# Moving a scan's early preparation and three output-projection tiles behind the last product of the phase before

## The chip, the cores and the metric

One Trainium2 chip. The same program runs on its 8 cores, each on its own share of the tokens; the cores do not talk to each other. The metric is the device time of the slowest core in microseconds, so a step counts when it is on the path of the core that ends last.

## What is computed

One encoder layer. From the normed input one projection gives q, k, v for a neighbourhood attention, and z, x, B, C and dt for a bidirectional state-space mixer. Both halves are joined by one output projection, added to the input, and followed by a normed gated feed-forward part. Cut to what matters here:

```python
xBC = silu(depthwise_conv(xBC, conv_w, conv_b))          # 5 taps, centred
dt_f = softplus(dt_f_raw + dt_bias_f); A_f = -exp(A_log_f)   # the same for the backward direction
y = ssd_scan(xs, dt_f, A_f, Bh, Ch) + flip(ssd_scan(flip(xs), flip(dt_b), A_b, flip(Bh), flip(Ch))) + D_skip * xs
    # inside: a_cs = cumsum(dt * A); L = exp(a_cs[l] - a_cs[s]) where l >= s, else 0
    # y_diag = (C.B * L) @ (x * dt);  y_off = C * exp(a_cs) @ state
g = y * silu(z); g = g * rsqrt(mean(g * g, per group) + eps) * ssm_norm_w
x = x + concatenate([att, g]) @ w_out
h2 = rmsnorm(x, norm2_w)
return x + (silu(h2 @ w_gate) * (h2 @ w_up)) @ w_down
```

## The kernel before

Each core owns 342 tokens (OWN), handled as three chunks of 114 (CH), and 128 model columns are one tile. All products are exact to about fp32: an operand is split into a rounded part (hi) and the rest (lo), and `split_products` (lines 81 to 87) does hi by hi, lo by hi and hi by lo, three TensorE instructions into one PSUM bank. ScalarE casts the hi part, VectorE or GpSimd subtracts to get the lo part.

The program is five phases, each a block of five hand-written instruction streams, one per engine, ordered by semaphores. Between phases all semaphores of the phase are cleared and all engines meet at a barrier (line 78), so no engine starts a phase before the slowest one has ended the last.

1. `project_phase` and `attention_phase` leave z and the attention output (`mix`, tiles 0 to 3).
2. `ring_phase` (line 882) goes over six blocks of 342 tokens, the core's own block last. For every block TensorE projects dt and six tiles (x, B; in the last block two more, for C), VectorE scales a tile by the norm (`scale_out`, L1199), ScalarE does the first tap and VectorE four more (`taps`, L1207); the block before is turned, weighted and summed into the running state (`turn`, `add_up`, `add_state`, L1262). At its end VectorE does `scale_out` of tile 7, `taps` of tile 6, `add_state`, `taps` of tile 7, and ScalarE two silus over `conv` (L1176). SyncE loads the constants at its start (L1055, L1057; everyone waits for all of them), then weights and inputs.
3. `scan_phase` (line 1506) is the scan over the core's own block. SyncE first loads constants (upto, ones, ident, d_skip, gain: L1652, L1655), then four of the eight 512 KB pieces of w_out (L1657), the residual x1 and norm2; the other four pieces follow as slots come free. Its start: split of B and C (L1786, L1788), products C by B (`products`), kept in `cb` through masks (`mask`, L1746); `sum_decays` (L1860, L1864) adds up the decays a within and over chunks, VectorE negates them (`neg_cs`, L1793) and makes `minus` (L1797), TensorE turns them (L1870), ScalarE and VectorE split them into `cs` (L1714, L1799); GpSimd makes `tri` and `unit`, splits the attention output (L1835) and the first w_out piece (L1645).
   Then 16 pairs (head, direction), two to each of eight steps p. For a pair n: `spread_cs` (L1894) broadcasts the decay sums over partitions; `exps_beyond` on ScalarE (L1675, L1678) makes `grown` and the part of the weights `m` beyond the chunk; `forbid` (L1901) adds a large negative triangle, `exps_within` (L1685) makes the part of `m` inside chunks; GpSimd makes `c_grown` (L1849); VectorE multiplies `m` by `cb` (`weights`, L1763); `weigh` (L1911, L1917) does the products into y. `exps_beyond(n + 2)` stands ahead of `exps_within(n)` and waits for `c_grown` of pair n. In every step from p = 1 on one tile of the attention's half of the output projection runs (`project_attention`, twelve instructions, one PSUM bank), and VectorE adds it to x1 (`add_out`, L1768). At the end the outputs are gated, squared (`add_squares`, L1939), normed and split.
4. `output_phase` (line 1982): the scans' half of the output projection, the norm, then up and gate tiles and the down projection. Weight pieces go through four slots. In the down part SyncE stores each finished output tile in the order of the loads (L2072, L2076).

ScalarE's order at the scan's start, before:

```python
act.preload_act_table_set(LOG_EXP)                     # exponential table
mix_high(ATT)
w_high(0)
act.wait_ge(cs_turned, 1)
act.wait_ge(zeroed, 2)
act.copy(cs[0:H2], ps[0:H2, SP[0], 0:OWN]).then_inc(cs_hi_done, 1)
act.wait_ge(neg_cs_done, 1)
exps_beyond(0)
exps_beyond(1)
```

## Time and profile before

| | us |
|---|---|
| median of 3 runs | 791.83 |
| lowest and highest run | 790.21, 797.01 |
| the profiled execution | 790.67 |
| its span (core 7, the slowest) | 788.8 |
| spans of the 8 cores | 773.7 to 788.8 |
| TensorE busy | 700.8 (89%) |
| VectorE, ScalarE, GpSimd busy | 443.7, 355.9, 181.5 |

The span goes from the first to the last instruction of the slowest core. A profile row gives the start in us from the span's start, the time busy, the engine and its line in the kernel, the operation, what it writes and reads, and in brackets how long the engine was idle before and what ended that. PE is TensorE's products, PEld its weight loads, DVE VectorE, ACT ScalarE, POOL GpSimd, SPq SyncE's queue. PEclk is the clock granted to TensorE as a share of 2.4 GHz. Rows of one line are merged ("x3"), and rows of an engine overlap by some 0.1 us, since one starts before the last has drained.

### The profile page before, as it was taken

What the parts mean: (1) busy time and instruction counts of PE and PEld (TensorE: products, weight loads), DVE (VectorE), ACT (ScalarE), POOL (GpSimd) and SP (SyncE); (2) the same over time, 40 slices, a digit from 0 to 9 for tenths busy, and PEclk for the clock granted to TensorE, in tenths of its full rate; (3) what the DMA queues carried; (4) which work ended last, traced back from release to release, by engine and by line L of the source; (5) the groups of instructions that cost most, each with busy time, mean ns of one, the idle gap of its engine ahead of it and who ended that gap; (6) DMA issues with size and microseconds to landing.
All of it is one profiled execution on the core that took longest, in us unless ns stands there. A gap on an engine that the chain in (4) does not pass through costs nothing. (4 is left out here: it accounts for less than half of the span.)

```text
span 788.8 us, 11201 instructions; the slowest of 8 cores (773.7 to 788.8 us)
## 1 busy us (share of the span) xinstructions
PE 700.8 (89%) x4325; PEld 642.5 (81%) x4325; DVE 443.7 (56%) x766; ACT 355.9 (45%) x595; POOL 181.5 (23%) x167
## 2 busy tenths in 40 slices
PE   2888889977779799999997489899999999999986
PEld 2887677755569799999997367689999999999886
DVE  4667231155548786877968667666455554533131
ACT  5574452155634455544453377464433334322120
POOL 0010011014425464754540443000110111100000
PEclk9999799989989899999999569999999999999999
DMA  8821020055245020100000601135444444424642
GB/s 231 258 84 51 27 81 1 1 160 184 90 152 200 22 73 1 73 1 1 1 2 0 228 27 56 59 127 164 134 158 133 135 143 131 141 61 131 132 123 66
DMA packets 27229, 75.80 MB, mean 96 GB/s; under 512 B 4002, under 2 KB 10374, under 8 KB 26536
## 3 DMA queue, kind: packets, MB, share of 16 engines
q1 hardware_dynamic: 27176, 75.08, 31.4%
q8 instruction: 35, 0.57, 0.3%
q14 instruction: 18, 0.15, 0.1%
HBM read 73.66 MB, written 1.40 MB: 95 GB/s over the span
## 5 line engine op out<-in xcount | busy, mean ns | idle before, releaser
L2144 DVE TENSOR_TENSOR first_w_lo<-first_w_raw,first_w_hi 128x1024 fp32r<-128x1024 f32 (+1 forms) x52 | 61.9, 1194 | 96.8 <-ACT first_w_hi L2097 96.8
L1207 DVE SCALAR_TENSOR_TENSOR conv<-r_ps,r_conv_w,conv 128x342 f32<-128x342 f32 x152 | 86.6, 572 | 7.7 <-ACT conv L1106 3.7
L85 PE MATMUL f_ps<-f_x_hi,first_w_hi 128*128 128x342 f32 x264 | 84.7, 321 | 0.0
L86 PE MATMUL f_ps<-f_x_lo,first_w_hi 128*128 128x342 f32 x264 | 84.5, 320 | 0.0
L87 PE MATMUL f_ps<-f_x_hi,first_w_lo 128*128 128x342 f32 x264 | 83.9, 318 | 0.0
L2097 ACT CAST first_w_hi<-first_w_raw 128x1024 fp32r<-128x1024 f32 (+1 forms) x52 | 52.8, 1018 | 62.2 <-DMA first_w_raw<-w_down_dram 38.9
L2212 POOL TENSOR_TENSOR f_hid_lo<-mix,f_hid_hi 128x342 fp32r<-128x342 f32 x22 | 20.3, 924 | 172.1 <-ACT f_hid_hi L2112 172.1
L86 PEld LDWEIGHTS f_ps<-f_x_lo,first_w_hi 128*128 128x128 f32 x264 | 50.0, 189 | 0.1
L87 PEld LDWEIGHTS f_ps<-f_x_hi,first_w_lo 128*128 128x128 f32 x264 | 49.8, 189 | 0.0
L85 PEld LDWEIGHTS f_ps<-f_x_hi,first_w_hi 128*128 128x128 f32 x264 | 49.6, 188 | 0.1
L85 PE MATMUL f_ps<-f_hid_hi,first_w_hi 128*128 128x342 f32 x132 | 43.3, 328 | 5.5 <-DVE first_w_lo L2144 5.5
L1106 ACT ACTIVATE conv<-r_ps,r_conv_b,r_conv_w 128x342 f32<-128x342 f32 x38 | 24.3, 640 | 42.5 <-DVE r_ps L1199 42.3
L86 PE MATMUL f_ps<-f_hid_lo,first_w_hi 128*128 128x342 f32 x132 | 42.9, 325 | 0.0
L87 PE MATMUL f_ps<-f_hid_hi,first_w_lo 128*128 128x342 f32 x132 | 42.7, 323 | 0.0
L2144 DVE TENSOR_TENSOR l_w_lo<-l_w_raw,l_w_hi 128x1024 fp32r<-128x1024 f32 (+1 forms) x18 | 21.5, 1195 | 36.1 <-ACT l_w_hi L2097 36.0
L1199 DVE TENSOR_TENSOR r_ps<-r_ps,r_rstd 128x346 f32<-128x346 f32 x38 | 19.8, 521 | 27.5 <-PE r_ps L87 27.5
L2097 ACT CAST l_w_hi<-l_w_raw 128x1024 fp32r<-128x1024 f32 (+1 forms) x18 | 18.5, 1027 | 37.1 <-PE f_ps L87 19.6
L85 PE MATMUL p_ps<-first_x_hi,first_w_hi 128*128 128x342 f32 x64 | 22.6, 352 | 13.9 <-DVE first_w_lo L405 13.9
L405 DVE TENSOR_TENSOR first_w_lo<-first_w_raw,first_w_hi 128x1024 fp32r<-128x1024 f32 x16 | 19.4, 1220 | 25.1 <-ACT first_w_hi L305 25.1
L2112 ACT CAST f_hid_hi<-mix 128x342 fp32r<-128x342 f32 x22 | 10.5, 479 | 50.0 <-DVE mix L2172 50.0
L85 PEld LDWEIGHTS f_ps<-f_hid_hi,first_w_hi 128*128 128x128 f32 x132 | 25.4, 192 | 6.3 <-DVE first_w_lo L2144 6.3
L85 PE MATMUL r_ps<-r_x_hi_odd,first_w_hi 128*128 128x346 f32 x88 | 30.4, 345 | 0.0
(320 smaller groups left out, 2128.3 us busy)
## 6 DMA issues: line engine op xcount, KB each, us to landing
first_w_raw<-w_up_dram SPq DMA_DIRECT2D x33, 512.0 KB, 3.6
first_w_raw<-w_pre_dram SPq DMA_DIRECT2D x16, 512.0 KB, 5.4
first_w_raw<-w_down_dram SPq DMA_DIRECT2D x12, 512.0 KB, 6.3
l_w_raw<-w_up_dram SPq DMA_DIRECT2D x11, 512.0 KB, 3.6
a_bias<-bias_dram SPq DMA_DIRECT2D x20, 262.7 KB
r_x_odd<-x_ring_dram SPq DMA_DIRECT2D x3, 1384.0 KB, 6.2
first_w_raw<-w_ssm_dram SPq DMA_DIRECT2D x8, 512.0 KB, 7.2
first_w_raw<-w_out_dram SPq DMA_DIRECT2D x6, 512.0 KB, 4.5
```

Source lines behind the costliest of these rows:

```text
L85: pe.matmul(out, w_hi, x_hi, start=first, stop=False, skip_group_check=shared)
L86: pe.matmul(out, w_hi, x_lo, start=False, stop=False, skip_group_check=shared)
L87: return pe.matmul(out, w_lo, x_hi, start=False, stop=last, skip_group_check=shared)
L405: dve.tensor_tensor(w_lo[:, r], w_raw[:, r], w_hi[:, r].bitcast(F32), ALU.subtract).then_inc(w_lo_done, 1)
L1106: act.activation(conv[:, j], conv_bank(i, j)[:, 0:OWN], ACT.Identity, scale=conv_w[:, j, 0:1], bias=conv_b[:, j:j + 1]).then_inc(tap0_done, 1)
L1199: dve.tensor_tensor(x, x, rstd[:, i % 2], ALU.mult).then_inc(scaled, 1)
L1207: dve.scalar_tensor_tensor(conv[:, j], conv_bank(i, j)[:, k:k + OWN], conv_w[:, j, k:k + 1], conv[:, j], ALU.mult, ALU.add).then_inc(tap_s ...
L2097: act.copy(w_hi[r][:, 0:width(n)], w_raw[r][:, 0:width(n)]).then_inc(w_hi_done, 1)
L2112: act.copy(hid_hi[:, f], hid[:, f % 2]).then_inc(hid_hi_done, 1)
L2144: dve.tensor_tensor(w_lo[r][:, c], w_raw[r][:, c], w_hi[r][:, c].bitcast(F32), ALU.subtract).then_inc(w_lo_done, 1)
L2212: pool.tensor_tensor(hid_lo[:, f], hid[:, f % 2], hid_hi[:, f].bitcast(F32), ALU.subtract).then_inc(hid_lo_done, 1)
```

## The change

In the ring's last block:

- SyncE also loads d_skip and gain with the constants at the ring's start. Behind the last ring load it loads the first two w_out pieces into slots of `w_raw`, and x1 into the space of the first x.
- TensorE does `sum_own_decays` ahead of tile 6's projection and `turn_cs` behind it, and behind tile 7's the attention's output tiles 0, 1 and 2.
- VectorE negates the sums and makes `minus` ahead of `scale_out` of tile 6; `add_state` and the taps of tile 6 now stand ahead of `scale_out` of tile 7; `cs_low` follows it; at the end it adds tiles 0 and 1.
- ScalarE casts the attention output and the two w_out pieces, and makes the hi part of `cs`.
- GpSimd makes tri, unit and the closed triangle (into `after`), zeroes cs and minus, and does the three lo parts.

The scan phase loses all of that, and the constants ones, ident, d_skip and gain are kept from the ring; upto is no longer loaded. The masks on the products C by B go: five plain copies for each group in place of ten masked products (what is outside the triangle is zero in m). The attention tiles 3 to 7 are done before the first step and in steps 1, 3, 4 and 6. Of w_out four pieces are loaded at its start (2, 3, 4 and 6). The phases share one PSUM tensor.

```diff
@@ ring_phase, SyncE
+                              (conv_b, cols["conv_b"]), (side, sides), (join, consts["join"]), (d_skip, rows["d_skip"]),
+                              (gain, ssm_gain)):
...
+            for n, seen in enumerate((TILES - FIRST_W, TILES - FIRST_W + 1)):
+                sp.wait_ge(w_lo_done, seen)
+                sp.dma_start(w_raw[:, OUT_RAW[n]], w_out[n]).then_inc(out_loaded[n], 16)
+            sp.wait_ge(sq_done, LAST)
+            sp.wait_ge(x_lo_done, 2 * (LAST - 1))
+            sp.dma_start(x1, x_ring[LAST][:, :, HALO:HALO + OWN]).then_inc(x1_loaded, 16)
+            sp.wait_ge(x1_loaded, 16)
@@ ring_phase, ScalarE
+            def out_high(n):
+                act.wait_ge(out_loaded[n], 16)
+                act.wait_ge(projected, proj_at(LAST, 1 + OUT_W[n]))
+                act.copy(w_hi[OUT_W[n]], w_raw[:, OUT_RAW[n]]).then_inc(out_hi_done, 1)
+
+            def cs_high():
+                act.wait_ge(cs_turned, 1)
+                act.wait_ge(zeroed, 1)
+                act.copy(cs[0:H2], ps[0:H2, SS, 0:OWN]).then_inc(cs_hi_done, 1)
...
+                    if i == LAST and c == 2:
+                        act.wait_ge(projected, PER * LAST)
+                        act.copy(x_hi[0][:, 0:ATT_TILES, 0:OWN], mix[:, 0:ATT_TILES]).then_inc(mix_hi_done, 1)
                 for j in range(4, tiles(i)):
                     if i == LAST and j == OWN_TILES - 1:
+                        cs_high()
                         act.preload_act_table(ACT.Silu)
                     tap0(i, j)
+                    if i == LAST and j in (5, 6):
+                        out_high(j - 5)
@@ ring_phase, VectorE
+            def negate_cs():
+                dve.wait_ge(own_summed, 1)
+                dve.tensor_scalar(neg_cs[0:CH], dt_tok, -1.0, None, ALU.mult).then_inc(neg_cs_done, 1)
+                dve.wait_ge(zeroed, 2)
+                for at in (0, LOW):
+                    dve.tensor_scalar(minus[at:at + H2], ident[at:at + H2, at:at + H2], -1.0, None, ALU.mult).then_inc(minus_made, 1)
+
+            def cs_low():
+                dve.wait_ge(cs_hi_done, 1)
+                dve.tensor_tensor(cs[LOW:LOW + H2], ps[0:H2, SS, 0:OWN], cs[0:H2].bitcast(F32), ALU.subtract).then_inc(cs_lo_done, 1)
...
-                for j in range(1 + NCH, tiles(i)):
+                for j in range(1 + NCH, tiles(i) if i < LAST else OWN_TILES - 1):
+                    if i == LAST and j == OWN_TILES - 2:
+                        negate_cs()
                     scale_out(i, j)
                     taps(i, j - 1)
...
             add_state(LAST - 1)
+            taps(LAST, OWN_TILES - 2)
+            scale_out(LAST, OWN_TILES - 1)
+            cs_low()
             taps(LAST, OWN_TILES - 1)
+            for o in range(OUT_RING - 1):
+                dve.wait_ge(out_done, o + 1)
+                dve.wait_ge(x1_loaded, 16)
+                dve.tensor_tensor(x1[:, o], ps[:, OUT_BANKS[o], 0:OWN], x1[:, o], ALU.add).then_inc(out_added, 1)
@@ ring_phase, GpSimd
+                if i == LAST:
+                    pool.tensor_scalar(tri[0:CH], after[0:CH], -FORBIDDEN, None, ALU.mult).then_inc(tri_made, 1)
+                    pool.tensor_copy(unit[:], ident[:]).then_inc(tri_made, 1)
+                    pool.wait_ge(exponents, LAST)
+                    pool.wait_ge(tri_made, 2)
+                    pool.tensor_scalar(after[0:CH], after[0:CH], -1.0, 1.0, ALU.mult, ALU.add).then_inc(upto_made, 1)
+                    pool.wait_ge(dt_turned, BLOCKS)
+                    pool.memset(cs[:].bitcast(F32), 0.0).then_inc(zeroed, 1)
+                    pool.memset(minus[:].bitcast(F32), 0.0).then_inc(zeroed, 1)
+                    pool.wait_ge(mix_hi_done, 1)
+                    pool.tensor_tensor(x_lo[0][:, 0:ATT_TILES, 0:OWN], mix[:, 0:ATT_TILES], x_hi[0][:, 0:ATT_TILES, 0:OWN].bitcast(F32),
+                                       ALU.subtract).then_inc(mix_lo_done, 1)
+                    for n in range(2):
+                        pool.wait_ge(out_hi_done, n + 1)
+                        pool.tensor_tensor(w_lo[OUT_W[n]], w_raw[:, OUT_RAW[n]], w_hi[OUT_W[n]].bitcast(F32), ALU.subtract) \
+                            .then_inc(out_lo_done, 1)
@@ ring_phase, TensorE
+            def project_attention(o):
+                pe.wait_ge(out_lo_done, o // OUT_STEP + 1)
+                pe.wait_ge(mix_lo_done, 1)
+                pe.wait_ge(xw_made, NCH * LAST)
+                pe.wait_ge(cs_lo_done, 1) if o == OUT_RING - 1 else pe.wait_ge(b_lo_done, NCH * LAST)
...
+                if i == LAST:
+                    sum_own_decays()
                 for t in range(TILES + 1, tiles(i) + 1):
                     project(i, t)
+                    if t == TILES + 1:
+                        turn_cs()
+            for o in range(OUT_RING):
+                project_attention(o)
@@ scan_phase
+    OUT_AT = {1: 4, 3: 5, 4: 6, 6: 7}
+    ADD_AT = {4: 4, 8: 5, 10: 6, 14: 7}
+    SPLITS = ((2, 1), (3, 3), (4, 0), (5, 1))
+    FIRST_SLOT = (None, 2, 1, 3)
+    HIGH_AT, LOW_AT = {2: 1, 4: 2, 9: 3}, {3: 1, 5: 2, 10: 3}
@@ scan_phase, SyncE
+            for n, r in SPLITS[:3]:
+                sp.dma_start(w_raw[r], w_out[n]).then_inc(w_loaded[r], 16)
+            sp.dma_start(w_raw[2], w_out[6]).then_inc(w_loaded[2], 16)
@@ scan_phase, ScalarE
             act.preload_act_table_set(LOG_EXP)
...
             exps_beyond(0)
             exps_beyond(1)
+            w_high(0)
@@ scan_phase, VectorE
+            split_bc(0)
+            add_out(OUT_RING - 1)
             for c in range(NCH):
                 weigh_x(0, c)
-            dve.wait_ge(cb_out, 5 * 2)
+            for sc in range(NCH):
+                keep_products(0, sc)
+            add_out(OUT_RING)
+            split_bc(1)
+            dve.wait_ge(cb_out, 5)
@@ scan_phase, TensorE
             for n in range(AHEAD - 1):
                 spread_cs(n)
+            turn_x(0)
+            for sc in range(NCH):
+                products(0, sc)
+            project_attention(OUT_RING)
+            forbid(0)
+            forbid(1)
             pe.wait_ge(xdt_done, 2 * NCH)
+            pe.wait_ge(out_added, 2)
             turn_x(1)
             spread_cs(AHEAD - 1)
```

## Rows read from the trace of the kernel before

**Rows 1.** Stretches of core 7: length, busy time of each engine, granted clock, DMA share, GB/s.

```profile
385.00:428.20 43.20, 43.20 (x287) 41.77 (x285) 34.08 (x79) 17.47 (x27) 11.54 (x15) 1.00 0.00 1
428.20:438.40 10.20, 0.01 (x1) 0.00 (x0) 7.81 (x15) 4.87 (x5) 0.80 (x2) 0.65 0.00 0
438.40:462.10 23.70, 15.19 (x55) 11.35 (x57) 14.77 (x30) 11.53 (x33) 12.15 (x11) 0.50 0.54 190
462.10:500.20 38.10, 37.49 (x307) 29.56 (x304) 27.57 (x45) 25.39 (x78) 12.09 (x11) 0.96 0.14 43
500.20:507.30 7.10, 3.47 (x16) 2.44 (x16) 3.99 (x8) 3.13 (x6) 1.66 (x1) 1.00 0.00 0
...
530.00:702.00 172.00, 172.00 (x1096) 172.00 (x1095) 88.78 (x113) 69.61 (x94) 20.32 (x22) 1.00 0.45 137
```

**Rows 2.** Timeline at the scan's start, SyncE and TensorE: start, us, instruction [idle before].

```profile
436.72 0.29 SPq L1652 DMA_DIRECT2D s_upto<-upto_dram  x1
...
443.34 0.58 PE L1860 MATMUL s_ps<-a,s_upto 114*114 114x24 f32 x2 [2.84 <-DMA l_ones<-ones_dram]
...
445.67 0.61 PE L85 MATMUL s_ps<-s_bc_hi 128*114 128x342 f32 x1
...
451.10 1.19 PE L1894 MATMUL s_ps<-s_cs,s_minus 128*128 128x342 f32 x3 [2.40 <-DVE s_cs L1799]
```

**Rows 3.** Page and timelines: the chain to the scan's first weighing, all engines.

```profile
first_w_raw<-w_out_dram SPq DMA_DIRECT2D x6, 512.0 KB, 4.5
...
439.57 1.37 SPq L1657 DMA_DIRECT2D first_w_raw<-w_out_dram  x3
...
444.95 1.05 ACT L1704 CAST first_w_hi<-first_w_raw 128x1024 fp32r<-128x1024 f32 x1 [5.59 <-DMA first_w_raw<-w_out_dram]
...
448.06 2.33 POOL L1645 TENSOR_TENSOR first_w_lo<-first_w_raw,first_w_hi 128x1024 fp32r<-128x1024 f32 x1
...
451.82 0.46 ACT L1675 ACTIVATE s_grown<-s_ps 128x342 f32<-128x342 f32 x1 [3.93 <-PE s_ps L1894]
...
455.92 0.85 ACT L1685 ACTIVATE s_m<-s_ps,s_neg_cs 114x114 f32<-114x114 f32 x3 [1.19 <-PE s_ps L1901]
456.65 1.05 ACT L1704 CAST first_w_hi<-first_w_raw 128x1024 fp32r<-128x1024 f32 x1
...
456.86 0.87 DVE L1763 TENSOR_TENSOR s_m<-s_m,s_cb 114x684 f32<-114x684 f32 x1 [3.13 <-issue]
...
458.14 0.79 POOL L1849 TENSOR_TENSOR s_c_grown<-s_grown,conv 128x342 f32<-128x342 f32 x1 [3.00 <-ACT s_grown L1675]
...
462.08 2.50 PE L1917 MATMUL s_ps<-s_m,s_xdt 114*64 114x114 f32 x20
```

**Rows 4.** Timeline of VectorE: the two instructions that make minus.

```profile
445.98 4.43 DVE L1797 TENSOR_SCALAR s_minus<-s_ident 16x16 fp32r<-16x16 f32 x2
```

**Rows 5.** Timeline of TensorE in the scan's body: an attention tile, and the last step.

```profile
476.52 0.32 PE L85 MATMUL s_ps<-first_x_hi,first_w_hi 128*128 128x342 f32 x1
...
478.50 0.80 PE L1911 MATMUL s_ps<-s_c_grown,state 128*64 128x342 f32 x4
...
495.12 0.84 PE L1939 MATMUL s_ps<-s_sq,l_ones 128*128 128x342 f32 x2
```

**Rows 6.** Timelines of VectorE and ScalarE at the ring's end.

```profile
424.43 0.53 DVE L1199 TENSOR_TENSOR r_ps<-r_ps,r_rstd 128x346 f32<-128x346 f32 x1 [0.71 <-PE r_ps L87]
...
428.24 0.53 DVE L1199 TENSOR_TENSOR r_ps<-r_ps,r_rstd 128x346 f32<-128x346 f32 x1 [0.99 <-PE r_ps L87]
...
434.73 0.77 ACT L1176 ACTIVATE conv<-conv 128x684 f32<-128x684 f32 x1 [3.49 <-DVE conv L1207]
```

**Rows 7.** Timelines of SyncE and TensorE at the ring's start.

```profile
226.37 0.42 SPq L1057 DMA_DIRECT2D r_a_log<-a_log_dram  x1
...
230.66 1.52 PE L1395 MATMUL r_ps<-r_ssum,r_ones 128*128 128x346 f32 x2 [2.84 <-DMA r_a_log<-a_log_dram]
```

**Rows 8.** Chain that ended last: a load of the last stage.

```profile
706.42 8.24 DMA first_w_raw<-w_down_dram
```

308 lines of the change are left out of this document (135 added, 173 removed).

## The prediction

> **What bounds the kernel now.** I began with the busy time by stretch [rows 1]. TensorE is what the ring and the feed-forward phase are bound by (the ring's last stretches and 172 us of the feed-forward phase show it busy throughout), and between them lies the place that the change touches. From the ring's last product at 428.2 to the scan's first at 438.4 it does nothing, and its granted clock falls (0.65 on average); up to 462.1 it runs at 0.50, the lower of its two levels (1.2 GHz). From 462.1 to 500.2 it is busy 37.49 of 38.10 us, the first of them still at the lower level. Then come 7.1 us in which the normed outputs are made and the phase is closed. So the time to win is the 25.4 us between the scan's first instruction, 436.72, and the first product over the weights m at 462.08 [rows 2, 3], and the question in the timelines was who ends that stretch. It is a chain of small things: constants that land late, so that the decay sums start at 443.34 and take until 445.67 at half clock; then the sign and split of the sums, with two 16x16 instructions on VectorE that take 4.43 us [rows 4]; the first spread product at 451.10 [rows 2]; ScalarE's exponentials from 451.82 and, after the forbidden products, 455.92 [rows 3].
>
> **The start of the scan.** Sums, their negation, turn and split, tri, unit and minus are made in the ring now, the constants stay in place, and x1 and the first output weights are there. What is left in front of the first weighing? Count from the scan's first instruction. ScalarE loads its table (some 1.3) and makes two sets of exponentials "beyond", 0.97 each (three of them from 451.82 to 454.73, where its wait of 1.19 before 455.92 begins): 3.2. Next in its order stands w_high of the first load. A 512 KB load of w_out lands 4.5 us after its issue (median of the page); the first one of before was cast 5.4 after it, with constants ahead of it; I take 4.5, with 5.4 and as much on the other side, 3.6, as the ends. The cast ends near 5.6. GpSimd has w_low in front of its c_grown products: 2.33, so 7.9, then 0.79 for the first: 8.7. ScalarE's third "beyond" waits for that product (two grown buffers): 9.7; the first "within", 0.73 (455.92 to the next start at 456.65), 10.4; then the same for the next: 11.4 and 12.1; VectorE's product into m 0.87: 13.0. All durations are of [rows 3]. So the first weighing starts 13.0 after the scan's start and not 25.4: **12.4 saved**. Beside that chain, and covered by it: VectorE splits B and C of group 0 (by 1.6), adds tile 2, weighs x (six instructions, to 4.1), copies the products (five, no masks, to 5.9) and adds tile 3 (7.6); TensorE spreads, turns x, makes three sets of products, tile 3 of the attention (twelve products, 1.98, [rows 5]) by 7.2, forbid at 7.5, turns the second x at 7.7 to 8.4. The cover ahead of 9.7 is about 2 us; if it goes, each late us counts.
>
> **The first weighing.** Its products take 2.50 at the lower clock [rows 3]. Will TensorE still have the higher one (2.4 GHz)? It now works until about 435.3 (below), rests some 2 us and is busy half of the next 8. In 500.2 to 507.3 it was busy 3.47 of 7.10 us and stood at 1.00; after a rest of 10.2 us it had fallen [rows 1]. I take the higher level: the same products take about 1.4, **1.1 saved**. Ends: 0 saved, and 2.7 lost against this if the level is low in the whole start (1.1 of it this, 0.8 as the spread of the fourth pair comes late behind tile 3 and the turns, 0.8 in the next step).
>
> **The body.** Seven steps remain, old length 500.2 less 464.58 = 35.6. Before, every one held an attention tile; now those of p = 1, 3, 4, 6. A step took 5.1 in the mean, and its tile 1.98 [rows 5], so TensorE would be done with one in 3.1 without it. But then ScalarE paces: two times 0.97 + 0.73 are 3.4, and a w_high stands in p = 2. Steps 5 and 2 give 5.1 - 3.4 = 1.7 and some 0.4 less: **3.0 saved**. Step 7 gives nothing, since it is the chain add_squares, norm, within, m and the last weighing from 495.12 to 500.2 [rows 5], which held tile 6 under it. Ends: 0 (each tile waits on its single bank for an add on VectorE) to 4.0 (both in full). In the closing 7.1 us an add leaves VectorE's order ahead of the last split: 0.25. The 20 masks of about 0.27 become ten copies; VectorE isn't the bound, nothing.
>
> **The ring's end.** TensorE is full there, so what is put in counts. The twelve products of the sums took 2.33 at half clock (443.34 to 445.67), so 1.1 at full [rows 2]; the turn about 0.3. The product of tile 6 ends at 425.5 instead of 424.4, and VectorE's chain after it starts late by that. From 424.4 to the last tap, which ScalarE's silu waited for until 434.7, it took 10.3, 1.0 of it idle before tile 7's scale (428.24); add_state and the taps of tile 6 stand ahead of that scale now, so the idle time goes. New are cs_low (a little under the 0.53 of a scale) and two adds of 0.43: 425.5 + 9.3 + 0.5 + 0.9 = 436.2. The silu of 0.77 [rows 6] ended the phase at 435.50; **0.7 lost**. Moved with it: three DMAs on SP behind the last ring load (two w_out, x1; the queue has nothing else, the DMA share there is 0.00 [rows 1]; the second weight waits for the split at 409.4, and x1 has until 435 to land); GpSimd's tri, unit, upto, two memsets (3.8), the split of mix (3.1) and two of weights (2.3 each), after 416, done by 430.2, with tile 2 due at 433; ScalarE's copies in waits of 2 to 4 us. Tiles 0 and 1 run 429.6 to 433.4, tile 2, which waits for cs_low at 432.8, to 435.3: all under VectorE's chain, 5.9 us of products that cost nothing here. The adds themselves lie beside the last silu (435.3 to 436.1), so their price is 0.1.
>
> The pair on minus took 4.43 because GpSimd was busy: both end with the GpSimd instruction beside them (448.06 and 450.39) [rows 3, 4]. In the ring it meets the split of a weight, 423.1 to 425.5, while VectorE would wait for tile 6 until 425.5 anyway: 0, at most 2 if GpSimd is late.
>
> The Trainium skill, Advanced Engine Details and Errata, section VectorE Performance Modes, says that two-port VectorE instructions (copies and casts in SBUF among them, a two-tensor operation on 32-bit data not) and GpSimd block each other over a shared port. By that the cast of split_bc(1), at 7.6, waits as well for GpSimd's w_low to end near 7.9, and would be hidden; with a load at 5.4 or later it would be first to eat the cover, some 0.5. The trace shows it for minus alone, and the sum stays.
>
> **The ring's start.** Two more constants are issued ahead of the four last ones. An issue is 0.42, with its gap 0.46; TensorE waited for the last constant, issued at 226.37, until 230.66 [rows 7]. So **0.9 lost**, passed on since that stage is a chain; ends 0 and 1.6.
>
> **Sum.** 12.4 + 1.1 + 3.0 + 0.25 - 0.7 - 0.9 = 15.1 us. The profiled execution took 790.67 (its span 788.8 and 1.9 around it): 775.6. The median of the runs shown, 791.83, lies 1.2 above it: 776.7, the forecast. The rivals' times are worked out from that median too. The feed-forward phase is full from its start to 702, so it passes the gain on.
>
> **Rivals.**
> 1. TensorE starts the scan at the lower level. For it: in 438.4 to 462.1 it was busy 64% of the time and was never let up [rows 1]. Against: that stretch began low. Price 2.7, so 779.4. The Trainium skill, TensorE: Matmul & The Clock Gate, section What's actually happening, says that the throttled state is the default and that activity releases it; by that this case is as likely as activity is thin, and the trace agrees (0.50 after the rest).
> 2. The first load of the scan is late. Four 512 KB loads are issued at once by eight cores, and the whole chain of 13.0 hangs on the first. If it lands at 7 and not at 4.5, and the steps without a tile give 0, the gain is 15.1 - 2.5 - 3.0 = 9.6: 782.2. Against it: 5.4 with the constants ahead.
> 3. Nothing to measure, gain under 8: both of the above, and a blocked minus of 2 that moves the phase's end. 2.7 + 2.5 + 3.0 + 2 off 15.1 leaves 4.9: 786.9.
> 4. Slower. In the last stage each output tile hangs on loads of w_down of some 8 us, seven in a row on the chain (8.24 at 706.42 [rows 8]), which SP issues behind stores. If the cores, whose feed-forward phases would be closer together, slow each other's loads, the gain goes back: 15.1 / 7 = 2.2 us more a load decides, so a landing of over 10.4; at 12 it is 776.7 + 7 x 3.8 = 803.3. For it: that stage is sensitive. Against: all eight cores get the same change and keep their distances.
>
> **How the numbers follow.** Forecast 0.60, rival 1 0.18, rival 2 0.12, rival 3 0.06, rival 4 0.04. The forecast's own range goes from 772 (3.6 for the load, 1.0 more in the body, nothing at the ring's start, and the lowest run of before) to 779; with rivals 1 and 2 up to 782.5. A measurement of this kernel tells about 1%, 8 us, from no change. Faster: 0.60 + 0.18 + 0.11; same 0.07; slower 0.04.
>
> **What would show it.** In the new profile: the lower-level stretch at the scan's start short or gone; attention products right behind the ring's last one, ended before VectorE's adds; the ring's end, counted from its tile 5, 0.7 later; first weighing 13 us after the scan's first instruction, with GpSimd's w_low and c_grown on its chain; steps near 5 with and 3.4 to 4 without a tile; TensorE's start in the ring 0.9 later. Wrong if the first "within" waits for a load or for tile 3, if minus takes over 1 us while TensorE waits, or if the last stage is longer than before.

## The result, and the profile after

Timed beside the kernel before in 20 executions of each, the changed kernel's ratio is 0.989 (95% interval 0.985 to 0.992): some 9 us less, where 15.1 were forecast. The medians over all executions, 794.08 and 795.21 us, lie closer together, since both hold disturbed executions (up to 838 and 850 us), which the ratio leaves out; the eight undisturbed executions of the changed kernel took 778.5 to 789.3 us, 785.7 in the median. Against the forecast of 776.7 us that is slower, and out of the range of 772 to 782.5. Two later timings, on two chips, gave 0.997 (0.992 to 1.002) and 0.992 (0.989 to 0.996).

The profiled execution took 781.89 us, its slowest core 780.0. Stretches of core 7, columns as in [rows 1]:

```profile
436.07:442.00 5.93, 3.93 (x24) 3.44 (x25) 5.29 (x15) 4.18 (x8) 0.00 (x0) 1.00 0.72 229
442.00:446.00 4.00, 3.87 (x17) 3.26 (x15) 1.98 (x3) 0.30 (x2) 3.80 (x3) 0.57 0.56 206
446.00:448.00 2.00, 0.40 (x3) 0.29 (x2) 0.75 (x2) 2.00 (x8) 1.97 (x2) 1.00 0.59 227
448.00:452.00 4.00, 3.30 (x13) 1.79 (x13) 3.87 (x8) 4.00 (x14) 2.57 (x2) 0.62 0.00 0
452.00:487.20 35.20, 30.70 (x271) 22.69 (x267) 23.30 (x35) 24.24 (x79) 10.89 (x11) 0.98 0.05 16
487.20:494.50 7.30, 2.92 (x4) 0.91 (x4) 3.14 (x6) 3.13 (x6) 1.62 (x1) 0.50 0.00 0
494.50:501.50 7.00, 6.89 (x28) 6.92 (x29) 3.21 (x5) 3.85 (x4) 0.00 (x0) 0.60 0.52 197
```

Read them against [rows 1]. On this core the stretch at 0.50 that held the whole start of the scan (23.7 us) is gone; in its place stand two short ones, 442 to 446 and 448 to 452. And there is a new one: the closing stretch was at 1.00 and is at 0.50 now, and the feed-forward phase begins in it (0.60).

Core 7 is not the rule. In three traces of the changed kernel (24 cores) the first 3 us of the scan were at 0.50 to 0.53 on 17 cores, at 0.80 or 0.81 on two and at 1.00 on five, core 7 among them. Core 2 stood at the lower level longest:

```profile
430.87:440.00 9.13, 8.04 (x29) 7.58 (x30) 5.38 (x15) 5.14 (x11) 4.19 (x4) 0.50 0.73 244
```

The start of the scan, timelines of all engines of core 7, in order of time, which answer to [rows 2, 3]:

```profile
436.07 0.33 SPq L1760 DMA_DIRECT2D first_w_raw<-w_out_dram  x1
...
440.61 0.38 PE L87 MATMUL late_ps<-s_bc_hi 128*114 128x342 f32 x1 [1.80 <-DVE s_cb L1847]
...
441.08 1.05 ACT L1806 CAST first_w_hi<-first_w_raw 128x1024 fp32r<-128x1024 f32 x1 [1.73 <-DMA first_w_raw<-w_out_dram]
...
442.20 2.37 POOL L1753 TENSOR_TENSOR first_w_lo<-first_w_raw,first_w_hi 128x1024 fp32r<-128x1024 f32 x1 [13.99 <-ACT first_w_hi L1806]
444.53 4.81 POOL L1930 TENSOR_TENSOR s_c_grown<-s_grown,conv 128x342 f32<-128x342 f32 x4
444.99 1.47 DVE L1853 TENSOR_TENSOR s_bc_lo<-conv,s_bc_hi 128x684 fp32r<-128x684 f32 x1
...
445.83 0.46 ACT L1776 ACTIVATE s_grown<-late_ps 128x342 f32<-128x342 f32 x1 [3.70 <-POOL s_c_grown L1930]
...
446.75 0.86 ACT L1786 ACTIVATE s_m<-late_ps,own_neg_cs 114x114 f32<-114x114 f32 x3
...
447.70 0.99 DVE L1869 TENSOR_TENSOR s_m<-s_m,s_cb 114x684 f32<-114x684 f32 x1 [1.25 <-ACT s_m L1786]
...
449.31 0.87 DVE L1869 TENSOR_TENSOR s_m<-s_m,s_cb 114x684 f32<-114x684 f32 x1
...
449.33 0.65 PE L1954 MATMUL late_ps<-own_cs,own_minus 128*128 128x342 f32 x1 [0.25 <-ACT s_m L1786]
...
450.76 1.41 PE L1971 MATMUL late_ps<-s_c_grown,state 128*64 128x342 f32 x4
451.96 1.33 PE L1977 MATMUL late_ps<-s_m,s_xdt 114*64 114x114 f32 x16
```

The chain is the forecast one: load (5.0 us), cast, GpSimd's split, c_grown, ScalarE's third beyond (it waited 3.70 for that), within, m. But it ends 15.9 us after the scan's first instruction and not 13.0 (14.5 in the mean over the 24 cores).

On core 0, whose clock was at 1.00 from some 3 us behind the scan's first instruction (433.32) on, the same place looks otherwise. Timeline of VectorE, then the first product over the weights m:

```profile
441.21 0.52 DVE L1873 TENSOR_TENSOR x_space<-late_ps,x_space 128x342 f32<-128x342 f32 x1 [1.31 <-PE late_ps L89]
441.65 1.13 DVE L1851 CAST s_bc_hi<-conv 128x684 fp32r<-128x684 f32 x1
442.81 1.46 DVE L1853 TENSOR_TENSOR s_bc_lo<-conv,s_bc_hi 128x684 fp32r<-128x684 f32 x1
444.19 1.45 DVE L1869 TENSOR_TENSOR s_m<-s_m,s_cb 114x684 f32<-114x684 f32 x1
445.57 0.74 DVE L1860 TENSOR_TENSOR s_xdt<-late_ps,dt 114x256 f32<-114x256 f32 x2
446.24 1.04 DVE L1869 TENSOR_TENSOR s_m<-s_m,s_cb 114x684 f32<-114x684 f32 x1
...
447.33 1.00 PE L1977 MATMUL late_ps<-s_m,s_xdt 114*64 114x114 f32 x14 [0.44 <-DVE s_m L1869]
```

VectorE has no pause between adding attention tile 3 and the second product into m, and the weighing waits for that product.

The ring's end, timeline of VectorE, which answers to [rows 6]:

```profile
418.75 0.52 DVE L1248 TENSOR_TENSOR late_ps<-late_ps,r_rstd 128x346 f32<-128x346 f32 x1
...
421.60 1.97 DVE L1319 TENSOR_SCALAR own_minus<-own_ident 16x16 fp32r<-16x16 f32 x2
423.60 0.53 DVE L1248 TENSOR_TENSOR late_ps<-late_ps,r_rstd 128x346 f32<-128x346 f32 x1
...
430.11 0.52 DVE L1248 TENSOR_TENSOR late_ps<-late_ps,r_rstd 128x346 f32<-128x346 f32 x1
...
433.64 0.93 DVE L1364 TENSOR_TENSOR x_space<-late_ps,x_space 128x342 f32<-128x342 f32 x2
```

Minus takes 1.97 us here, up to the moment at which tile 6 is scaled. The phase's end, timeline of TensorE:

```profile
487.11 1.51 PE L1999 MATMUL late_ps<-s_sq,own_ones 128*128 128x342 f32 x2
488.91 1.51 PE L1999 MATMUL late_ps<-s_sq,own_ones 128*128 128x342 f32 x2 [0.30 <-ACT s_sq L1792]
494.61 0.62 PE L87 MATMUL late_ps<-first_x_hi,first_w_hi 128*128 128x342 f32 x1 [4.19 <-PEq L80]
```

The sums of squares, 0.84 a pair before [rows 5], take 1.51, TensorE then has nothing for 4.2 us, and the first product of the next phase is at half clock.

Stage by stage, from the timelines of all eight cores in three traces of each kernel (24 cores each, two of each taken with the experiments), means in us:

| stage | before | changed | difference | forecast |
|---|---|---|---|---|
| to the ring's r_ones load | 218.0 | 219.3 | +1.3 | 0 |
| that load to the scan's first instruction | 214.3 | 217.3 | +3.0 | +1.6 |
| scan's first instruction to first weighing | 24.4 | 14.5 | -10.0 | -12.4 |
| first to second weighing | 6.9 | 7.3 | +0.4 | with the next row |
| second to eighth | 29.5 | 27.4 | -2.1 | -4.1, both |
| eighth to the feed-forward phase | 8.6 | 8.9 | +0.3 | -0.25 |
| to that phase's sum of squares | 21.2 | 21.8 | +0.6 | 0 |
| to the end | 259.8 | 261.1 | +1.3 | 0 |

### The profile page after: what moved, and what is told of

Read it like the earlier page. It is cut to its first block and busy times, and to the rows that moved or that the text cites. A ratio compares the mean times of both kernels' runs of the same rounds, so it can differ in the third digit from the quotient of the medians.

```text
span 780.0 us, 11180 instructions; the slowest of 8 cores (768.4 to 780.0 us)
## 1 busy us (share of the span) xinstructions
PE 702.2 (90%) x4325; PEld 644.9 (83%) x4325; DVE 437.3 (56%) x754; ACT 355.3 (46%) x595; POOL 185.7 (24%) x169
## 5 line engine op out<-in xcount | busy, mean ns | idle before, releaser
L1256 DVE SCALAR_TENSOR_TENSOR conv<-late_ps,r_conv_w,conv 128x342 f32<-128x342 f32 x152 | 86.6, 572 | 7.9 <-ACT conv L1138 3.8
L89 PE MATMUL late_ps<-f_x_hi,first_w_lo 128*128 128x342 f32 x264 | 84.7, 321 | 0.0
L87 PE MATMUL late_ps<-f_x_hi,first_w_hi 128*128 128x342 f32 x264 | 84.7, 321 | 0.0
L88 PE MATMUL late_ps<-f_x_lo,first_w_hi 128*128 128x342 f32 x264 | 84.2, 319 | 0.0
L88 PEld LDWEIGHTS late_ps<-f_x_lo,first_w_hi 128*128 128x128 f32 x264 | 50.0, 189 | 0.1
L87 PEld LDWEIGHTS late_ps<-f_x_hi,first_w_hi 128*128 128x128 f32 x264 | 49.6, 188 | 0.1
L89 PEld LDWEIGHTS late_ps<-f_x_hi,first_w_lo 128*128 128x128 f32 x264 | 49.7, 188 | 0.0
L87 PE MATMUL late_ps<-f_hid_hi,first_w_hi 128*128 128x342 f32 x132 | 44.0, 333 | 5.0 <-DVE first_w_lo L2197 5.0
L88 PE MATMUL late_ps<-f_hid_lo,first_w_hi 128*128 128x342 f32 x132 | 43.5, 329 | 0.0
L89 PE MATMUL late_ps<-f_hid_hi,first_w_lo 128*128 128x342 f32 x132 | 43.3, 328 | 0.0
L1248 DVE TENSOR_TENSOR late_ps<-late_ps,r_rstd 128x346 f32<-128x346 f32 x38 | 19.8, 522 | 25.2 <-PE late_ps L89 25.0
```

The source lines that it names most:

```text
L87: pe.matmul(out, w_hi, x_hi, start=first, stop=False, skip_group_check=shared)
L88: pe.matmul(out, w_hi, x_lo, start=False, stop=False, skip_group_check=shared)
L89: return pe.matmul(out, w_lo, x_hi, start=False, stop=last, skip_group_check=shared)
L1248: dve.tensor_tensor(x, x, rstd[:, i % 2], ALU.mult).then_inc(scaled, 1)
L1256: dve.scalar_tensor_tensor(conv[:, j], conv_bank(i, j)[:, k:k + OWN], conv_w[:, j, k:k + 1], conv[:, j], ALU.mult, ALU.add).then_inc(tap_s ...
```

## The experiments

Where nothing else is said, each is an edit of the changed kernel, and the numbers are read from the timelines of its eight cores. "Start" is the time from the scan's first instruction to the first weighing.

**1. Tile 7 back at the end.**

```diff
-    OUT_AT = {1: 4, 3: 5, 4: 6, 6: 7}
-    ADD_AT = {4: 4, 8: 5, 10: 6, 14: 7}
+    OUT_AT = {1: 4, 3: 5, 4: 6}
+    ADD_AT = {4: 4, 8: 5, 10: 6}
...
             put(1)
+            add_out(KD - 1)
...
                 add_squares(j)
+            project_attention(KD - 1)
```

> The last attention tile (o = 7, twelve products) stands behind the scan's last products again, as before the change, and its add behind the last put; step 6 of the weighing loses it. Theory A (the clock): in the changed kernel TensorE has too little to do from 487 on, its granted clock falls to 0.50 and the feed-forward phase starts at it, which costs some 1.3 us from the start of that phase to its sum of squares (22.2 against 20.9 us, medians over the cores) and makes add_squares 1.5 us instead of 0.84. With the tile back: add_squares near 0.85, the clock back near 1.00 in the closing stretch, and 20.9 to 21.2 us from the start of the feed-forward phase to its squares; weighing to that start unchanged or up to 0.5 shorter, as step 6 is shorter too. Theory B (order of loads or VectorE's extra work makes that start longer, not the clock): the 22.2 us stay within 0.3.

The feed-forward start took 21.4 us on every core (changed kernel: 21.1 to 22.6), so theory A holds for that stage. The six steps took 26.1 in place of 27.3. From the last weighing to the phase 8.5 us on four cores and 10.5 on the four whose stretch there was at 0.67, which wasn't expected. Scan's first instruction to sum of squares: 78.1 in the median, changed kernel 79.5.

**2. The split of the first weight later.**

```diff
-            w_high(0)
             for n in range(PAIRS):
...
                 exps_within(n)
+                if n == 0:
+                    w_high(0)
...
-            w_low(pool, 0)
             for n in range(PAIRS):
+                if n == 3:
+                    w_low(pool, 0)
```

> The cast and split of the scan's first output weight are moved from ahead of the pairs to behind the first within (ScalarE) and ahead of the fourth pair's c_grown (GpSimd), so that the first weighing doesn't hang on the first load. Theory A (the load, landed 5.0 us after its issue, and its split end in front of the chain): the first weighing starts 2.0 to 3.0 us earlier, so 11.7 to 12.7 from the scan's start to it in place of 14.7, and the weighing steps behind it keep their length within 0.5. Theory B (TensorE's own work at half clock, attention tile 3 and the forbidden products, ends just as late): at most 0.8 is saved. Theory C (the split is only paid later, in the step that needs the weight): the start is 2 to 3 us earlier and the steps take that much longer.

Start 13.5 in the median (changed kernel 14.6), the second weighing no earlier (21.7 and 21.3). The 1.1 is nearest to the 0.8 of theory B, and the first step is longer by as much, which is theory C. The timelines of ScalarE and VectorE, core 0, show the next wall, the forbidden products behind attention tile 3, and the late split in a new place:

```profile
446.53 0.85 ACT L1786 ACTIVATE s_m<-late_ps,own_neg_cs 114x114 f32<-114x114 f32 x3 [3.83 <-PE late_ps L1963]
...
450.04 1.92 DVE L1870 TENSOR_TENSOR s_m<-s_m,s_cb 114x684 f32<-114x684 f32 x1 [0.37 <-ACT s_m L1786]
```

The second product into m takes 1.92 us now that GpSimd's split runs beside it (0.87 in [rows 3] for one product into m).

**3. Tile 3 in the gap between the B C products.** In TensorE's order project_attention(OUT_RING) goes ahead of products(0, 2).

> Attention tile 3 is taken ahead of the last B C products of group 0 in place of behind them, where TensorE stands idle 1.8 us for VectorE's copies of the earlier ones. Theory A: the idle time is filled, the forbidden products end 1 to 1.8 us earlier, but the first weighing, which waits for the first load's split, starts at the same time within 0.4. Theory B: TensorE's end (the spread and the forbidden products) is the wall: the first weighing starts 1 us earlier or more. Clock: with less idle time the low stretch at 442 to 446 us comes later or stays away.

Start 15.0: theory A, TensorE's idle 1.8 us wasn't on the chain.

**4. The ring's tiles nearly left out.** `for k in range(ATT_TILES)` becomes `for k in range(1)` in the ring.

> The three attention tiles in the ring have only three of their twelve products each (the inner sum over the other three slices of the attention's output is left out), 27 products and some 4.4 us of TensorE less. Theory A (they lie wholly beside VectorE's chain): from the r_ones load to the scan's start 216.9 within 0.3, but TensorE rests 5 to 6 us before the scan's first product and starts the scan at a lower clock than 1.00, so that the scan's start is 0.5 to 2 us longer. Theory B (the tiles are what made the ring's end 0.8 longer than forecast): 0.5 to 1.0 shorter.

This kernel leaves out nine of the twelve products of each of the three tiles. 217.5 for the stage and 17.3 for the ring's end: the tiles cost nothing in the ring (A). All eight cores began the scan at 0.50 (17 of 24 in the changed kernel), but the start was 14.4, no longer than in the changed kernel, so A's second half fell. The steps behind the second weighing took 28.8 in place of 27.3 on four of the eight cores, and to the sum of squares it was 81.0 (79.5), so that the tiles are without worth for the clock isn't shown.

**5. Two parts of the ring.** d_skip and gain are issued behind x[1]; minus is made by GpSimd.

> Two separate stages of the ring, one edit each, read apart. (a) Start: the constants d_skip and gain are loaded behind the ring's second input instead of ahead of the last four constants. Theory A (those two issues are what delays the ring's start): from the r_ones load to the first scaling by r_rstd 11.0 us, as before the change (changed kernel 12.1, medians over the cores). Theory B (other traffic or chance between the cores): it stays at 12 or more. (b) End: minus, two 16x16 instructions, is made by GpSimd in place of VectorE. In the changed kernel VectorE's last three scalings and the rest of the ring's end took 17.3 us from tile 5's scaling to the scan's first instruction on every core, before the change 15.8. Theory A (the 2 us pair on VectorE delays its chain): 0.3 to 0.6 less, 16.7 to 17.0. Theory B (it only fills a wait for tile 6, as forecast): 17.2 to 17.4. Theory C (GpSimd's queue, two instructions longer, ends the split later and with it the ring): 17.5 or more.

(b) Ring's end 17.5. Timelines of GpSimd and VectorE, core 7:

```profile
419.08 0.57 POOL L1470 TENSOR_SCALAR own_minus<-own_ident 16x16 fp32r<-16x16 f32 x2
...
426.55 0.53 DVE L1249 TENSOR_TENSOR late_ps<-late_ps,r_rstd 128x346 f32<-128x346 f32 x1 [1.81 <-PE late_ps L89]
```

The pair takes 0.57 there, and VectorE now waits 1.81 us for tile 6 instead of spending 1.97 on minus. So minus cost nothing, as forecast; the 0.2 more speak for theory C at most. (a) is settled below.

**6. Added products at the end.** 8 behind each late sum of squares, 14 behind the last.

> Adds work only: 8 products without a use (128x342, into a free bank) behind each of the last sums of squares and 14 behind the last of them, where the changed kernel's TensorE stood idle 4 us. Theory A (the clock at the phase's end costs): from the start of the feed-forward phase to its sum of squares 20.9 to 21.4 us in place of 22.2, as with tile 7 in that place (21.4), and 8.2 to 8.5 from the last weighing to the start of that phase in place of 8.8; together 1.0 to 1.6 shorter. Unlike tile 7 moved back, the weighing steps stay at 27.3. Theory B (it was tile 7's move that shortened it, not the clock): 22.2 stays.

Feed-forward start 21.4 (A); last weighing to the phase 8.3 on five cores and 9.7 on three; the steps kept their 27.3. From the last weighing to the sum of squares that is 30.1 in the mean (changed kernel 30.7, before 29.8). With tile 7's experiment this shows the clock, not tile 7's move itself, as the price of the lighter end. Timeline of TensorE, core 0:

```profile
482.41 0.74 PE L1999 MATMUL late_ps<-s_sq,own_ones 128*128 128x342 f32 x2
482.73 2.63 PE L2034 MATMUL late_ps<-first_x_hi,first_w_hi 128*128 128x342 f32 x14
487.47 0.42 PE L87 MATMUL late_ps<-first_x_hi,first_w_hi 128*128 128x342 f32 x1 [2.12 <-PEq L80]
```

**7. Added products in the scan's start**, ten between the second and third B C products.

> Adds work only: ten products without a use, 1.6 us at the full clock, stand in TensorE's idle time between the second and the third B C products of group 0. Theory A (the idle time lets the clock fall in the scan's start, which costs up to 2.7 us in the first step): no core has the first step at 8.4 to 9.0 us any more, as two of eight cores had in the changed kernel; all are at 6.3 to 6.9, and from the scan's start to the second weighing 20.9 to 21.7 on all cores (changed kernel 20.9 to 23.8, median 21.6). Theory B (the waits later in the stage let it fall): spread as before, and the first weighing up to 0.5 later.

No core had a first step over 7.5, but on five of eight the later steps took 28.8 in place of 27.3 (two of 24 cores of the changed kernel), and to the sum of squares it was 81.1. The low stretch had moved on.

**8. Forbidden products and weights m first**, on top of 2.

```diff
-            for sc in range(NCH):
+            for sc in range(NCH - 1):
                 products(0, sc)
-            project_attention(OUT_RING)
             forbid(0)
             forbid(1)
+            products(0, NCH - 1)
+            project_attention(OUT_RING)
...
-            add_out(OUT_RING)
-            split_bc(1)
...
                 weights(n)
+                if n == 0:
+                    add_out(OUT_RING)
+                    split_bc(1)
```

> On top of the late split of the first output weight: TensorE issues the first two forbidden products ahead of the third B C products and of attention tile 3, and VectorE makes the first weights m ahead of adding tile 3 and of splitting B and C of group 1. Theory A (after the late split the wall was this order, tile 3 ahead of the forbidden products and the split and add ahead of the weights): the first weighing starts 10.5 to 12 us after the scan's first instruction (13.5 with the late split alone, 14.7 in the changed kernel), and the second weighing 19 to 20.5 (21.7 and 21.6). Theory B (the steps behind it are paced by VectorE and ScalarE, pair by pair, from their own start): the first weighing moves but the second stays at 21 to 22.

On the two cores at 1.00 throughout, start 12.15 and second weighing 19.6; on the others 14.0 to 16.1 and 21.4 to 22.4. The order moves both; a low stretch takes it back. Core 4's timelines:

```profile
443.23 3.01 POOL L1753 TENSOR_TENSOR first_w_lo<-first_w_raw,first_w_hi 128x1024 fp32r<-128x1024 f32 x1 [1.36 <-ACT first_w_hi L1806]
...
444.85 1.76 DVE L1852 CAST s_bc_hi<-conv 128x684 fp32r<-128x684 f32 x1
...
446.12 0.46 ACT L1776 ACTIVATE s_grown<-late_ps 128x342 f32<-128x342 f32 x1 [2.97 <-PE late_ps L1957]
```

ScalarE waits for the fourth spread product, behind tile 3 and the second turn of x. Hence the next, with three timed kernels beside it.

**9. The fourth spread product early**, on top of 8.

```diff
             products(0, NCH - 1)
+            pe.wait_ge(xdt_done, 2 * NCH)
+            spread_cs(AHEAD - 1)
             project_attention(OUT_RING)
-            pe.wait_ge(xdt_done, 2 * NCH)
             pe.wait_ge(out_added, 2)
             turn_x(1)
-            spread_cs(AHEAD - 1)
```

> The kernel with the late split and the early weights, and the fourth spread product taken ahead of attention tile 3 in place of behind it and the second turn of x. Theory A (ScalarE waited 3.0 us for that product, with the first weighing behind it): on cores whose clock stays up the first weighing starts 10 to 11 us after the scan's first instruction (12.15 before this edit) and the second 17.5 to 19 (19.6). Theory B (the second turn of x and the split of B and C are the wall): 12.0 or more. Cores with a low stretch add 1.5 to 2.5 to either.

Start 12.3 to 12.9 and second weighing 18.9 to 19.8 on all cores, though six of the eight began the scan at 0.50 to 0.52. The second is what theory A expected, the start less (12.3 for 10 to 11): the turn and the split of B and C stand ahead of it, as B said. The spread over the cores is down to 0.9 us.

**10. The changed kernel again.**

> The changed kernel itself, timed beside the others of this call for a ratio against the kernel before on the same chip. By the stages of the traces (scan's start 9.7 and weighing 2.0 shorter, ring 2.9 and feed-forward start 1.3 longer) 7.5 to 9 us less than before, a ratio of 0.989 to 0.991. Were it the forecast's 15, it would be 0.981.

0.997 (0.992 to 1.002): neither the stages' sum nor the forecast.

**11. As 9, with added products** in the start (seven) and at the end.

> As the kernel with the early fourth spread product, with products without a use where TensorE stands idle: seven between the second and third B C products of group 0, and 8 and 14 behind the last sums of squares as before. By the parts: scan's start to second weighing 18 to 20 (21.6 in the changed kernel), last weighing to the sum of squares of the feed-forward phase 29.7 (31.0): 3 to 5 us less than the changed kernel, 11 to 14 less than the kernel before, a ratio of 0.982 to 0.987. If the low stretch of the clock only moves to a later place, scan's start to the sum of squares stays within 1.5 of the 80.7 of the changed kernel.

To the second weighing 19.7, as without them, so those in the start do nothing now. From the last weighing to the sum of squares 31.1, where 29.7 was expected and 9 has 31.3: at the end they win next to nothing here. To the sum of squares 78.2; ratio 0.993 (0.989 to 0.997), out of what was expected.

**12. As 11, with tile 7 at the end** in place of the added products there.

> As the filled kernel, but with attention tile 7 behind the last sums of squares in place of the products without a use there. The step it leaves is 1.2 shorter (26.1 in place of 27.3 for the six steps), the end 8.5 and 21.4 where the clock stays up, so 1 us less than the filled one: from the scan's start to the sum of squares 75 to 77. Where the stretch behind the last weighing starts at the low level the tile costs 2 us more, as on four of eight cores when it alone was put back (10.5 in place of 8.5).

To the sum of squares 75.7 (two cores 77.7 and 78.2); ratio 0.990 (0.985 to 0.996).

**13. The kernel before, twice more, and the changed one a third time.**

> The kernel before once more, for its stages. Theory A (the last stage gives the gain back in the changed kernel, as in rival 4): from the feed-forward's sum of squares to the end 255 us or less here, against 259 to 261 in two traces of the changed kernel. Theory B (that stage is as long in both, its length chance): 257 to 262. Ring from the r_ones load to the scan's start: 213 to 215 if the 2.9 us are the change's, 216 or more if half of them was chance.

> As the run ahead of it: the same kernel and the same expectations, to have 24 cores of the kernel before.

> The changed kernel once more, traced and timed. If the stages tell the whole, the median over the cores is 6 to 8 us below that of the kernel before and the slowest core as much, a ratio of 0.990 to 0.992; if the differences between cores hide a part, the fastest core is 7 to 8 us below, the slowest 1 to 4, a ratio of 0.995 to 0.999, as in the second timing (0.997).

Before: last stage 257.0 and 261.8 (medians), ring 214.5 and 213.7. So rival 4's place gives nothing back that can be told from chance, which is 5 us there, and the ring's price is the change's. The changed kernel: ratio 0.992 (0.989 to 0.996), last stage 265.2. That ratio is the one expected if the stages tell the whole.

**14. The clean version**: 9, with tile 7 last as in 1.

> The changed kernel with the late split of the first output weight, the forbidden products and the weights m early, the fourth spread product ahead of attention tile 3, and tile 7 behind the last sums of squares; no added products. By the stages as the kernel with the seven added products and tile 7: 19.7 from the scan's start to the second weighing, 26.1 for the next six steps, 75.7 to the sum of squares (80.7 in the changed kernel), so 4 to 5 us less than the changed kernel in the same call and a ratio to the kernel before of 0.985 to 0.991. If the products added between the B C products kept the clock up, the start is 0.5 to 2 us longer than theirs on some cores.

To the sum of squares 75.7, second weighing 18.9 to 19.7; ratio 0.988 (0.983 to 0.994) beside the 0.992 of the changed kernel, timed together. The stages show the gain of 4 us; the two ratios alone don't, since their intervals overlap. Without the added products, timelines of core 4, whose scan begins at 432.05:

```profile
439.81 1.61 DVE L1852 CAST s_bc_hi<-conv 128x684 fp32r<-128x684 f32 x1
...
441.01 0.46 ACT L1776 ACTIVATE s_grown<-late_ps 128x342 f32<-128x342 f32 x1 [1.38 <-PE late_ps L1958]
...
441.45 1.34 DVE L1854 TENSOR_TENSOR s_bc_lo<-conv,s_bc_hi 128x684 fp32r<-128x684 f32 x1
...
444.36 1.39 PE L1981 MATMUL late_ps<-s_m,s_xdt 114*64 114x114 f32 x20
```

ScalarE's wait for the fourth spread product is gone; the 1.38 us here is for the fifth, which still stands behind tile 3 and the second turn of x. VectorE's split of B and C, 1.61 and 1.34 us, ends at 442.79, and the second product into m and the weighing follow it.

**15. The two constants later**, alone and in the clean version.

```diff
-                              (conv_b, cols["conv_b"]), (side, sides), (join, consts["join"]), (d_skip, rows["d_skip"]),
-                              (gain, ssm_gain)):
+                              (conv_b, cols["conv_b"]), (side, sides), (join, consts["join"])):
...
             sp.dma_start(x[1], x_ring[1]).then_inc(x_loaded[1], 16)
+            for tile, src in ((d_skip, rows["d_skip"]), (gain, ssm_gain)):
+                sp.dma_start(tile[:], src).then_inc(x1_loaded, 16)
```

> The changed kernel with d_skip and gain loaded behind the ring's second input. Stretch from the r_ones load to the fifth scaling by r_rstd after the first, mean over the cores. Theory A (the two issues ahead of the last constants delay the start): 31.2 to 32.2, as before the change (31.7). Theory B (chance, or other traffic): 32.8 to 33.5, as in the changed kernel. The ring's end 17.3 in both.

> The clean version (late split, early weights, early fourth spread, tile 7 behind the last sums of squares) with the same edit. Theory A: 31.2 to 32.2 in that stretch, scan's start to the sum of squares 75.7 as without the edit, and a ratio to the kernel before of 0.982 to 0.989. Theory B: 32.8 to 33.5, and the ratio of the clean version, 0.988.

31.6 and 32.4 us, with 5's (a) 32.0 over 24 cores. Before it was 31.7 and in the changed kernel 33.0 (24 cores each), in eleven other kernels of this study with its ring 33.3; single cores spread by 1.2 to 1.9 us (one deviation), so the 1.0 to 1.3 between are two to three and a half of their errors: theory A, though the second run alone lies between. Neither kernel has a ratio to the kernel before (773.5 us, once; 772.8 to 831.0 us in eight executions), so what it is worth in the total isn't shown.

## Why the prediction was wrong

Numbers in round brackets, as (2), are those of the experiments.

**The start of the scan, 12.4 forecast, 10.0 measured.** The mechanism was right, and so was the chain as far as ScalarE's third "beyond", which begins 8.75 us after the scan's first instruction in the mean over 24 cores (forecast 8.7). That has some luck in it: the first cast begins at 4.2 for 4.5, and GpSimd takes longer. Of the 2.4 us missing, 0.9 isn't in the change at all: the start was 25.4 us on core 7 before, from which the forecast was worked out, and 24.4 in the mean.

The other 1.5 is the step that failed, the cover of "about 2 us" for what the other engines do beside the chain.

- VectorE, 0.8 us. By the forecast's times its split of B and C of group 1 would have ended at some 9.0 (7.6, then 0.53 and 0.87), ahead of the first product into m at 10.4. In the mean it ended at 10.8, since attention tile 3 came late (behind TensorE's wait of 1.5 to 1.8 us for VectorE's copies, and in part at half clock) and the split itself was stretched. The first product into m began at 11.0, on 11 of the 24 cores right at the split's end, and took 1.23 for 0.87; with x weighed behind it, the second ended at 13.8 for 13.0. Core 0 above shows it without a low clock.
- TensorE, 0.6 us in the mean, 0.05 to 0.6 on 17 cores and 1.1 to 1.8 on seven. The sum let the weighing begin at the end of the second product into m. On core 7 that was 450.18, and TensorE still had the spread product, which waits for ScalarE's second within, three B C products of group 1 and the state's part, 449.33 to 451.96, most of it at half clock.

Taking the load off the chain moved the start by 1.1 and the second weighing by nothing (2), where GpSimd's split came to lie beside the products into m; with the order of TensorE and VectorE changed as well it was 1.7 and 2.2 in the mean (9). The new order without the late split wasn't tried.

**The first weighing at full clock, 1.1 forecast, nothing measured.** Two steps of it failed. The forecast took TensorE at 1.00 when the scan begins, and on 19 of 24 cores it wasn't. And where the clock was up the products took about 1.4, as forecast, and still nothing came of it: from the first to the second weighing 6.9 before, 7.3 now. That step isn't TensorE's but a chain of exponentials and products into m, and where a low stretch falls in it, it takes 7.5 to 9.0. Rival 1 (low clock all through the start, price 2.7) came true on four cores, core 2 among them, which were at 0.50 for some 9 us: 23.7 to 23.8 us from the scan's first instruction to the second weighing, 20.7 to 22.2 on the others. Most of the others had one low stretch or two, at places that differ. The Trainium skill, TensorE: Matmul & The Clock Gate, section What's actually happening, says that the throttled state is the default and that activity releases it. The granted clock agrees in kind (1.00 through the ring, 0.57 and 0.62 in stretches in and behind which TensorE waits), not in measure: on core 2 TensorE was busy 8.04 of 9.13 us and stayed at 0.50. Adding products in one gap only moved the low stretch (7).

**The body, 3.0 forecast.** On core 7 the seven steps went from 36.7 to 33.5, the forecast's size; over 24 cores, with the step above, 1.7. Steps 2 and 5, which lost their tile, gave 2.0 and 1.1 us, together the 3.0 that was forecast for them. What the sum left at nothing is the rest: step 1 is 0.4 longer (the low stretches), step 3 by 0.3, and step 6, which holds tile 7 now, by 0.8 (4.55 before, 5.37; 3.99 without the tile, in 1).

**The closing and the feed-forward start, -0.25 and 0 forecast, +0.3 and +0.6 measured.** The prediction said that the passes pass the gain on and named no price for taking tile 7 from the end. It had been the cover of the closing stretch [rows 1, 5]. Experiments 1 and 6 show the price. On the nine cores whose closing stretch was at 0.79 to 0.86 it took 8.24 us, the 0.3 less that was forecast, and the feed-forward start was 0.7 longer.

**The ring's end, 0.7 forecast, 1.5 measured** (15.8 to 17.3 us from tile 5's scaling, to 0.1 the same on every core). Sums and turn put tile 6 off by 1.3 (3.53 to 4.85 from tile 5's scaling) for a forecast 1.1. From tile 6's scaling to the scan it was 12.47 for 12.29, where 0.4 less was forecast; 0.3 of that is the phase's closing, 1.50 after the last instruction of VectorE in place of 1.22 after ScalarE's silu, and 0.3 VectorE's chain to the last tap, 10.1 for 9.8. Minus (5) and the three tiles (4) cost nothing, as forecast.

**The ring's start, 0.9 forecast**, 1.3 measured, by the constants (15).

**What is left.** These stages add up to 7.8 us saved. The three traces' remaining 2.6, ahead of the ring and in the last stage, lie within the differences between executions. Whether the slowest core gets all of it isn't settled. Over executions of the sort that the ratios compare, as far as each core's time is listed (37 of before, 27 of the changed kernel, not all on the same chips), the fastest core went from 773.3 to 766.9, the median core from 780.9 to 776.5, the slowest from 788.3 to 785.4. On one chip at a time it differs: in the timing of 10 the median core gained 3.2 and the slowest 0.9, in that of 13 they gained 7.2 and 5.4. Low stretches at different places explain 2 to 4 us on single cores; nothing here was tried on the rest. Rivals 2 (782.2) and 3 (786.9) have the right size for partly wrong reasons: the load wasn't late (cast 4.2 us after the scan's start in the mean, 5.0 on core 7), and minus held up nothing.

## What to carry to other kernels

When a stall goes, list for each engine what it still has to do ahead of the instruction that was stalled, in its own order, with that engine's own waits: a chain through the others isn't the whole sum. Work that is moved off a stretch may also have held TensorE's clock there, so price the stretch it leaves as well as the one it goes to; in the final order real work (tile 7, 12 and 14) did that better than added products (11). On eight cores read a stage on all of them before trusting one core's trace, before the forecast as well as after it: core 7 was 0.9 us off the mean before and among the few at full clock after.

## What the hardware showed that wasn't expected

The low stretches are short and fall differently on cores that run the same program. TensorE's idle time ahead of the scan's first product is 2.7 us on cores 0, 2 and 7 alike; behind it core 0 was at half clock for some 3 us, core 2 for 9, core 7 not until 442. What decides between them wasn't found. On core 2 of the changed kernel a second low stretch fell in the first step (9.0 us), on core 4 one fell later (28.9 for 27.3). Windows of core 2, columns as above:

```profile
444.00:446.00 2.00, 1.79 (x16) 1.28 (x18) 1.68 (x4) 2.00 (x8) 1.26 (x1) 1.00 0.00 0
...
452.00:455.00 3.00, 3.00 (x20) 2.34 (x20) 0.91 (x2) 0.73 (x3) 0.64 (x1) 0.66 0.59 179
455.00:462.00 7.00, 6.98 (x63) 5.45 (x59) 5.20 (x9) 5.24 (x19) 2.86 (x3) 1.00 0.01 2
```

VectorE and GpSimd stretch each other both ways. In 8 the cast of B and C took 1.76 us beside GpSimd's split, 0.53 elsewhere, and the split 3.01 for 2.37. In the changed kernel c_grown took 1.20 and not 0.79, and the split into bc_lo beside it 1.47 for the 0.87 that the same instruction takes for group 0. The Trainium skill, Advanced Engine Details and Errata, section VectorE Performance Modes, says that GpSimd's instructions and VectorE's two-port ones block each other; by that rule, for the cast, the trace agrees. The prediction had weighed it for that cast alone and left it out of its sum; bc_lo's two-tensor instruction has no two-port mode by that section, so the rule would leave it at 0.87, and the measured 1.47 decides. What stretched it and c_grown wasn't tried.
